# Four rearrangements in a hybrid attention, mLSTM and expert kernel: a slab loaded in four pieces, query products moved forward, shares listed in split operands, and two unit splits moved forward

**Profile.** One profiled execution on the slowest core, in us unless ns is written; L12 is line 12 of the kernel. 1 busy time (PEld: TensorE's weight loads), 2 busy tenths in 40 slices (PEclk: granted clock), 3 DMA queues, 4 the chain that ended last, 5 costly groups with the idle time before them and its releaser, 6 DMA issues.

```text
span 2187.1 us, 29917 instructions
## 1 busy us (share of the span) xinstructions
PE 2128.7 (97%) x9668; PEld 1654.2 (76%) x9668; DVE 1556.3 (71%) x1675; ACT 1326.2 (61%) x1621; POOL 404.8 (19%) x414
## 2 busy tenths in 40 slices
PE   6999899999999999999899999999999999999998
PEld 6888677776667888888767777777777777777776
DVE  6777444754444334335689999999999999999986
ACT  5565443443323433224378888878888788888884
POOL 3333100201231000001211213212112222122210
PEclk9999999999999999999799999999999999999999
DMA  4110232320112343335699999999999999999993
GB/s 192 58 58 29 96 116 77 140 70 29 49 39 96 96 135 110 121 96 163 234 348 382 386 395 383 388 395 384 391 382 384 395 385 387 384 384 389 390 385 116
DMA packets 87096, 516.01 MB, mean 236 GB/s; under 512 B 13125, under 2 KB 14149, under 8 KB 36265
## 3 DMA queue, kind: packets, MB, share of 16 engines
q1 hardware_dynamic: 79448, 498.30, 59.5%
q0 software_dynamic: 7296, 16.79, 3.3%
q10 hardware_dynamic: 288, 0.09, 0.0%
HBM read 504.91 MB, written 19.40 MB: 240 GB/s over the span
## 4 chain that ended last, share of the span: by engine, by line
PE 49%; DVE 1%; DMA 0%; ACT 0%; issue 0%; POOL 0%; POOLq 0%; DVEq 0%; ACTq 0%
PE bank L2276 9%; PE bank L2278 8%; PE bank L2277 8%; PE bank L2269 8%; PE bank L2270 8%; PE bank L2311 4%; PE bank L2298 1%; PE bank L2287 1%; PE bank L2360 1%; DVE moe_lo L2259 1%; DMA out<-y_daT 0%; PE bank L2347 0%; DVE y_daT L2336 0%; ACT moe_hi L2252 0%; PE bank L2349 0%
## 5 line engine op out<-in xcount | busy, mean ns | idle before, releaser
L2259 DVE TENSOR_TENSOR moe_lo<-moe_raw,moe_hi 128x2048 fp32r<-128x2048 f32 x382 | 855.5, 2285 | 7.1 <-ACT moe_hi L2252 5.4
L2252 ACT ACTIVATE moe_hi<-moe_raw 128x2048 fp32r<-128x2048 f32 x380 | 723.6, 1914 | 62.6 <-PE bank L2278 54.3
L173 ACT ACTIVATE unit_hi<-unit_raw 128x1024 fp32r<-128x1024 f32 x116 | 122.2, 1059 | 241.1 <-DMA unit_raw<-in_w_units 235.0
L179 DVE TENSOR_TENSOR unit_lo<-unit_raw,unit_hi 128x1024 fp32r<-128x1024 f32 x116 | 145.3, 1258 | 162.3 <-ACT unit_hi L173 161.7
L2489 POOL DMA_INDIRECT out<-moe_y,moe_LS x32 | 107.5, 3360 | 681.2 <-ACT moe_y L2453 681.2
L2276 PE MATMUL bank<-moe_hi,moe_XTh 128*128 128x512 f32 x540 | 215.9, 400 | 0.0
L2278 PE MATMUL bank<-moe_hi,moe_XTl 128*128 128x512 f32 x540 | 211.5, 392 | 0.0
L2277 PE MATMUL bank<-moe_lo,moe_XTh 128*128 128x512 f32 x540 | 211.0, 391 | 0.0
L2269 PE MATMUL bank<-moe_hi,moe_XTh 128*128 128x512 f32 x480 | 194.4, 405 | 2.7 <-DVE moe_lo L2259 2.7
L2270 PE MATMUL bank<-moe_lo,moe_XTh 128*128 128x512 f32 x480 | 190.7, 397 | 0.0
L2276 PEld LDWEIGHTS bank<-moe_hi,moe_XTh 128*128 128x128 f32 x540 | 101.6, 188 | 43.6 <-issue 24.3
(11 more groups left out here) (408 smaller groups left out, 4351.2 us busy)
## 6 DMA issues: line engine op xcount, KB each, us to landing
moe_raw<-in_w_moe SPq DMA_DIRECT2D x384, 1024.0 KB, 7.6
unit_raw<-in_w_units SPq DMA_DIRECT2D x116, 512.0 KB, 3.6
da_slab<-in_w_qkv SPq DMA_DIRECT2D x8, 1536.0 KB, 6.7
y_caT<-in_x SPq DMA_DIRECT2D x4, 512.0 KB, 6.0
yda_d<-y_daT SPq DMA_DIRECT2D x1, 2048.0 KB, 6.3
y_daT<-in_blocks_qk SPq DMA_DIRECT2D x1, 2048.0 KB, 11.3
y_daT<-yda_d SPq DMA_DIRECT2D x1, 2048.0 KB, 8.1
y_daT<-in_x SPq DMA_DIRECT2D x1, 2048.0 KB, 8.4
```

The source lines that it names most:

```text
L173: K.nc.scalar.activation(K.whi[:, i, :], K.wraw[:, i, :], ACT.Copy).then_inc(K.s_whi, 1)
L179: K.nc.vector.tensor_tensor(K.wlo[:, i, :], K.wraw[:, i, :], K.whi[:, i, :].bitcast(F32), ALU.subtract).then_inc(K.s_wlo, 1)
L2252: nc.scalar.activation(HI[ring(n, pos)][:], RAW[pos][:], ACT.Copy).then_inc(s_hi, 1)
L2259: nc.vector.tensor_tensor(LO[pos][:], RAW[pos][:], HI[ring(n, pos)][:].bitcast(F32), ALU.subtract).then_inc(s_lo, 1)
```

**Old kernel.**

| | us |
|---|---|
| time before, median of 3 (lowest, highest) | 2190.43 (2186.09, 2191.0) |
| profiled execution, its own time | 2188.8 |
| its span | 2187.1 |
| TensorE busy | 2128.7 (97% of the span) |
| VectorE, ScalarE, GpSimd busy | 1556.3, 1326.2, 404.8 |
| one product of 128x512 in the experts, busy; start to start at the full clock | 0.39; 0.23 |
| granted TensorE clock, mean; at 1060 to 1080 us | 0.984; 0.50 |

**Reference program.**

```python
# SEQ 512, D_MODEL 1024, 8 differential-attention heads, 4 cross-attention heads,
# 32 experts, top 4, D_FF 1024, everything in float32
def reference(x, mem, ...):
    xn = rms_norm(x, attn_norm_g)
    da_q, da_k, da_v, ml_x, ml_z, ca_q, gate_pre = split_cols(xn @ w_in, IN_SIZES)
    y_da = diff_attention(da_q, da_k, da_v, ...)
    y_ml = mlstm_branch(ml_x, ml_z, ...)
    y_ca = memory_cross_attention(ca_q, mem, ...)
    g = sigmoid(gate_pre + b_gate)
    mix = g[0] * (y_da @ w_branch_da) + g[1] * (y_ml @ w_branch_ml) + g[2] * (y_ca @ w_branch_ca)
    h = x + mix @ w_out
    return h + moe_ffn(rms_norm(h, ffn_norm_g), ...)

def moe_ffn(xn, ...):
    top_v, top_i = top_k(xn @ router_w + router_b, 4); top_w = softmax(top_v)
    # each expert: its tokens are gathered, then
    #   gate, up = x @ w_gate_up + b_gate_up, clamped;  a = (up + 1) * gate * sigmoid(1.702 * gate)
    #   y = (a @ w_down + b_down) * share, added to the token's row
```

**Patch.** The first weight slab is loaded by four transfers of two of its eight parts each, and ScalarE waits for each piece before it splits it. The products of the query's first unit with the first two tiles of x (twelve products) are made ahead of the last head's `turn_on` instead of in the next stage. The shares are split into high and low parts (one ScalarE copy and one VectorE subtraction for each half of the tokens), and listed by products of 64 columns with both parts side by side, which VectorE adds at the end. The high and low parts of the second expert's first two units are made ahead of the wait for the store instead of behind it.

```diff
--- before
+++ after
...
+    s_piece = [K.sem(f"prep_slab{i}") for i in range(3)] + [K.s_daw[0]]
...
     def _(sp):
         for t in range(TT):
             sp.dma_start(x_sb[:, t, :], A["x"][t * P:(t + 1) * P, :]).then_inc(s_in[t], 16)
-        sp.dma_start(K.da_slab[0][:], A["w_qkv"][0]).then_inc(K.s_daw[0], 16)
+        for i in range(4):
+            sp.dma_start(K.da_slab[0][:, 2 * i:2 * i + 2, :], A["w_qkv"][0][:, 2 * i:2 * i + 2, :]).then_inc(s_piece[i], 16)
         sp.dma_start(K.rope[:], A["rope"]).then_inc(s_rope, 16)
         sp.dma_start(K.dag[:], A["dag"]).then_inc(s_rope, 16)
         sp.dma_start(K.lam[:], A["lam"]).then_inc(s_rope, 16)
...
         act.dma_start(K.cols[:], A["cols"]).then_inc(s_const, 16)
         for t in range(TT):
             square(act, t, x_sb[:, t, :])
-        act.wait_ge(K.s_daw[0], 16)
         for i in range(4):
+            act.wait_ge(s_piece[i], 16)
             nc.scalar.activation(K.da_shi[0][:, 2 * i:2 * i + 2, :].rearrange("p k n -> p (k n)"),
                                  K.da_slab[0][:, 2 * i:2 * i + 2, :].rearrange("p k n -> p (k n)"),
                                  ACT.Copy).then_inc(K.s_slab_hi, 1)
...
                 mm = nc.tensor.matmul(pj[t][:], K.memL[:, k, x], K.whi[:, u, w], start=False, stop=(k == KT - 1))
             if t == 1:
                 mm.then_inc(s_ku, 1)
+
+        def ca_query(h, t):
+
+            if t == 0:
+                pe.wait_ge(K.s_wlo, 5)
+                pe.wait_ge(s_exp, START + h * 8 + 6)
+            for j in range(2):
+                w, x = slice(j * 512, (j + 1) * 512), slice(t * P, (t + 1) * P)
+                nc.tensor.matmul(Sb[0][t][:], K.xnH[:, j, x], K.whi[:, 0, w], start=(j == 0), stop=False)
+                nc.tensor.matmul(Sb[0][t][:], K.xnH[:, j, x], K.wlo[:, 0, w], start=False, stop=False)
+                nc.tensor.matmul(Sb[0][t][:], K.xnL[:, j, x], K.whi[:, 0, w], start=False, stop=False)
 
         def turn_qk(n, i, first=False):
             if i < TT - 1:
...
                 scores(h + 1, 1 - par, 1)
             if more2:
                 proj(h + 2, par, 0, BACK)
+            if not more:
+                ca_query(h, 0)
+                ca_query(h, 1)
             turn_on(h)
 
         proj(0, 0, 0)
...
                     pe.wait_ge(s_rowA, NR * n + 2)
             pe.wait_ge(K.s_wlo, q * 4 + i + 1)
             H, L = (K.xnH, K.xnL) if what == "q" else (K.memH, K.memL)
-            for t in range(tiles):
+            for t in range(2 if what == "q" and n == i == 0 else 0, tiles):
                 for j in range(2):
                     k, w, x = 2 * i + j, slice(j * 512, (j + 1) * 512), slice(t * P, (t + 1) * P)
                     out = K.banks[bank + t][:]
...
     RS = rt("told_shares", 3072, 16 * NE)[:].rearrange("p (k t e) -> p k t e", k=TOPK, t=TT)
+    R2 = rt("told_split", 1024, 16 * 2 * NE, R32)[:].rearrange("p (k t f e) -> p k t f e", k=TOPK, t=TT, f=2)
...
 
         def listed_shares():
             for h in range(2):
-                pe.wait_ge(s_rw, h + 1)
+                pe.wait_ge(s_rl, h + 1)
                 for k in range(TOPK):
                     for t in range(2):
-                        mm = nc.tensor.matmul(K.banks[7][:, 0:NE], G[h][:, k, t, :].bitcast(F32), RS[:, k, 2 * h + t],
+                        mm = nc.tensor.matmul(K.banks[7][:, 0:2 * NE], G[h][:, k, t, :],
+                                              R2[:, k, 2 * h + t].rearrange("p f e -> p (f e)"),
                                               start=(h + k + t == 0), stop=(h == 1 and k == TOPK - 1 and t == 1))
             mm.then_inc(s_ls, 1)
 
...
             nc.scalar.activation(ex[:, :, H[h]], ex[:, :, H[h]], ACT.Exp).then_inc(s_exd, 1)
             if h == 0:
                 moe_hi(3)
+        act.wait_ge(s_lg, TT)
+        for h in range(2):
+            act.wait_ge(s_rw, h + 1)
+            nc.scalar.activation(R2[:, :, H[h], 0, :], RS[:, :, H[h]], ACT.Copy).then_inc(s_rh, 1)
         act.wait_ge(s_cbT, 1)
         nc.scalar.activation(K.combT[:], K.banks[4][0:3 * NE, :], ACT.Copy).then_inc(s_ch, 1)
 
...
         spots(1)
         told_shares(0)
 
+        def told_rest(h):
+            dve.wait_ge(s_rh, h + 1)
+            nc.vector.tensor_tensor(R2[:, :, H[h], 1, :], RS[:, :, H[h]], R2[:, :, H[h], 0, :].bitcast(F32),
+                                    ALU.subtract).then_inc(s_rl, 1)
+
         tok, one = K.banks[3][:, 0:NE], K.banks[3][:, NE:2 * NE]
         into = lambda f: K.first[:, :, f]
         dve.wait_ge(s_li, 2)
         chain(nc.vector.tensor_scalar(rb2[:], one, -float(FAR), float(FAR), ALU.mult, ALU.add))
         nc.vector.tensor_tensor(into(0), tok, rb2[:], ALU.add).then_inc(s_first, 1)
         told_shares(1)
+        told_rest(0)
 
         dve.wait_ge(s_pos, 3)
         nc.vector.scalar_tensor_tensor(keys[:], K.banks[2][0:NE, NE:2 * NE], 64.0, tie, ALU.mult, ALU.add)
...
         chain(nc.vector.tensor_scalar(above[:], keys[:], key[:], None, ALU.is_gt))
         chain(nc.vector.tensor_reduce(rank[:], above[:], AX, ALU.add))
         nc.vector.tensor_scalar(seated[:], seat, rank[:], None, ALU.is_equal).then_inc(s_seat, 1)
+        told_rest(1)
         chain(nc.vector.tensor_scalar(less[:], rank[:], NBIG - 0.5, float(P - NS), ALU.is_gt, ALU.mult))
         nc.vector.tensor_scalar(K.orec[:].rearrange("p (b f) -> p b f", f=2)[:, :, 1], orow, less[:], None, ALU.subtract)
         chain(nc.vector.tensor_tensor(cnt[:], cnt[:], less[:], ALU.add))
...
         dve.wait_ge(s_seated, 1)
         nc.vector.tensor_copy(K.order[:], K.banks[6][0:1, 0:NE])
         dve.wait_ge(s_ls, 1)
-        nc.vector.tensor_copy(into(2).bitcast(F32), K.banks[7][:, 0:NE]).then_inc(s_first, 1)
+        chain(nc.vector.tensor_copy(rb2[:], K.banks[7][:, 0:NE]))
+        nc.vector.tensor_tensor(into(2).bitcast(F32), K.banks[7][:, NE:2 * NE], rb2[:], ALU.add).then_inc(s_first, 1)
         dve.wait_ge(s_ch, 1)
         nc.vector.tensor_tensor(K.combT[2 * NE:3 * NE, :], K.banks[4][2 * NE:3 * NE, :], K.combT[2 * NE:3 * NE, :].bitcast(F32),
                                 ALU.subtract)
...
             silu(act, 0, 0, count(0, 1))
             hi(act, 0, 10)
             hi(act, 0, 11)
+            for pos in range(2):
+                hi(act, 1, pos)
             act.wait_ge(K.s_acc, 16)
             keep_x_hi(act, 1, 1, SMALL[0])
             keep_a_hi(act, 0, 0, None)
-            for pos in range(2):
-                hi(act, 1, pos)
             silu(act, 0, 1, count(0, 9))
             for pos in range(2, 5):
                 hi(act, 1, pos)
...
             lo(dve, 0, 10)
             swiglu(dve, 0, 0, count(0, 3))
             lo(dve, 0, 11)
+            for pos in range(2):
+                lo(dve, 1, pos)
             keep_x_lo(dve, 1, 1, SMALL[0])
             keep_a_lo(dve, 0, 0)
-            for pos in range(4):
+            for pos in range(2, 4):
                 lo(dve, 1, pos)
             with dve.Fori(0, PAIRS - 1) as it:
                 pair(it, turn)
```

More of the change, by code:

```diff
@@ L1678, in stage_mix @@
     (s_wx, s_xhi, s_xlo, s_c, s_ss, s_rs, s_hn, s_hd, s_tr, s_trk, s_lg, s_ind, s_pos, s_ex, s_exd, s_rw, s_oh, s_li,
-     s_first, s_nb, s_off, s_cb, s_cbT, s_b1, s_bh, s_mhi, s_mlo, s_seat, s_seated, s_rg, s_tk, s_ls, s_dh, s_dl, s_ch) = (K.sem("rt_" + n) for n in (
+     s_first, s_nb, s_off, s_cb, s_cbT, s_b1, s_bh, s_mhi, s_mlo, s_seat, s_seated, s_rg, s_tk, s_ls, s_dh, s_dl, s_ch, s_rh, s_rl) = (K.sem("rt_" + n) for n in (
          "out_units", "out_units_hi", "out_units_lo", "const", "sumsq", "rstd", "hn", "hn_stored", "hnT", "hnT_kept",
@@ L1682, in stage_mix @@
          "shares", "sharesT", "bias_up", "bias_hi", "moe_hi", "moe_lo", "seat", "seated", "router_gain", "told_tokens",
-         "listed_shares", "bias_down_hi", "bias_down_lo", "shares_hi"))
+         "listed_shares", "bias_down_hi", "bias_down_lo", "shares_hi", "told_hi", "told_lo"))
     CONSTS = 16 * 17
```

**Predicted.** The prediction took TensorE, busy for 97% of the span, to bound the kernel. Gains of 1.3, 2.3, 1.2 and 3.7 us sum to 8.5; 2190.4 less 8.5 is 2182 us, range 2176 to 2188.

**Effect.** The edit saved 0.59% of the run time.

The kernel took 2176.6 us (median of five runs, 2172.54 to 2178.28) against 2188.07 us (2186.09 to 2191.0) of the kernel before beside it. The ratio is 0.9941, with a 95% interval of 0.9925 to 0.9957: 12.9 us sooner by the ratio, between 9 and 16. The ratio is estimated from all runs of both kernels, so it need not equal that of the two medians, which lie 11.5 us apart.

What follows compares the result with a forecast made beforehand.

Steps and rivals of the forecast that it cites:

- The query products: TensorE's 2.9 us wait for the last head's output takes twelve products of some 2.8 us; 2.3 us gained.
- The slab in pieces: At the start, VectorE's 1.33 us idle before the low parts goes, so the first product comes 1.3 us sooner.
- The shares: Shares' products take 3.8 us instead of 7.04; after the split's added operations and VectorE's longer tail, 1.2 us gained.
- The unit splits: In the experts' stage, splits made during ScalarE's store wait shorten TensorE waits of 2.7 and 2.5 us; 3.7 us gained.
- way to a slower result: Shares' and query products wait longer, only the expert part gains, experts' clock stays low: about 2198 us; slower given 0.06.

**Why the prediction was right in direction and too small.**

The main cause of the measured outcome is that the twelve query products filled a wait of TensorE that cost nearly twice its length: with this part alone the kernel was 5.7 us faster (3.5 to 7.7), the greatest of the four parts, out of 12.9 us (9 to 16) of the whole.

The prediction counted 8.5 us, 2182 us from 2190.4, and the kernel took 2176.6, inside its range of 2176 to 2188 us but close to the fast end. Of the 5.4 us between the two, 2.3 are that the kernel before took 2188.07 us beside the new one and not 2190.4; the rest is that the change was worth more than 8.5 us. Part by part:

- **The query products: counted 2.3 us, measured 5.2 in the trace and 5.7 in the runs.** This is the term that was mis-sized. The prediction counted the twelve products' own 2.8 us, less 0.5 for a low part that might come late. It took the wait of 2.9 us, in which TensorE waits for the last head's output, as worth its length at most and left out the clock, although the same trace had the granted clock at 0.66 from 250 to 260 us. In the kernel before, TensorE stood idle for 2.91 us, made four transposes, stood idle for another 1.85 us at the change of stage, and then ran its first products with starts 0.43 us apart, at 1.2 GHz, before the step fell to 0.23 us, at 2.4 GHz. The clock, at 1.00 until then, fell in the second of these waits; in one of the three traces without this part it fell in the first. With the twelve products in the first wait, the idle times are 0.17 and 1.86 us and the clock stays at 1.00. When the products were made in the wait and thrown away, so that TensorE did more work and not less, the way from the head's transposes to cross attention's first product with the memory was still 2.46 us shorter (24.34 us, before 26.80) and the kernel 3.1 us faster (1.1 to 5.0): that is the clock's share by itself. With the products moved and not made again it was 21.64 us; these other 2.70 us are the twelve products' own time. The 0.5 us held back were not needed: VectorE had the low part ready, and the transposes waited only 0.17 us.
- **The slab in pieces: counted 1.3 us, seen 1.5 to 1.8.** VectorE's low parts follow its scaling of x without the 1.33 us of waiting. Five traces without it have the first product with the slab at 19.28 to 19.55 us, the one with it at 17.79. That was read from traces alone; the part was not run by itself.
- **The shares: counted 1.2 us, measured 1.76 to the experts' start, and with this part alone 2.0 (0 to 4.2) in the runs.** The sixteen products took 3.62 us against the 3.8 counted. Of the 3.2 us saved the prediction gave 2.0 back, by estimate, for the split ahead of the products and for VectorE's longer tail behind them. The split cost a wait of 1.8 us; the tail cost nothing, with 5.19 us from the end of these products to the experts' start and 5.18 before. After that the clock rose about 0.6 to 1.2 us sooner in the experts' stage in both traces with this part; that this is its doing is argued from six executions, two of them with this part, and not shown.
- **The unit splits: counted 3.7 us, measured 2.5 in the kernel after.** The prediction had the next splits and the gated product (an expert's `a`) come sooner by the 3.72 us that ScalarE no longer spends behind the store. That was so: from one transposes of a gated product to the next it is 13.69 us (1101.63 - 1087.94), before 17.33 (1119.02 - 1101.69), 3.6 us less. But the prediction took these out of two TensorE waits, 2.7 and 2.5 us, for the unit's low part and for the gated product, and TensorE's waits fell only by 1.9: the first went, the second grew to 3.4, because TensorE reached it sooner and the gated product still hangs on splits that ScalarE makes after the store has landed. The rest of the gain is products between the waits that had run at half the clock. Behind the longer wait the clock falls again, and eight products and the folded one run slowly; so 0.7 us are given back by the start of the first folded product (the product that adds the two halves of a bank's rows), which leaves 2.9, and 0.4 more by its end, since its pair of products took 1.47 us instead of 1.07. Alone, the splits brought 2.0 us (-0.2 to 3.9), which the runs don't tell from nothing; the traces, from a first gated product's transposes to that folded one, give 17.78 and 18.57 us with the splits moved and 20.25 to 21.66 without.

By the traces the parts come to 1.5 + 5.1 + 1.8 + 1.0 + 2.5 = 11.9 us, where the 1.0 is the sooner clock at the experts' start; the runs of the three parts alone and the slab's 1.5 come to 5.7 + 2.0 + 2.0 + 1.5 = 11.2. Both lie in the measured range. Most of the 3.4 us by which 11.9 exceeds the predicted 8.5 is the 2.5 us of clock behind the query products.

The prediction's way to a slower result was that products which now wait for VectorE lengthen the gaps, and that the half clock lasts some 25 us longer at the experts' start. Its 2198 us is about 1 us under its own terms: 25 us at half the clock cost 12.5, which with the 3.7 gained gives 2199. Nothing of it came: the router's end was 1.76 us shorter, and the clock at the experts' start did not rise later.

Two statements of the Trainium skill bear on this. Its page "TensorE: Matmul & The Clock Gate", section "HAM oscillation — how this bites in real kernels", tells that a wait between bursts of products can put the clock down, so that the next burst starts slow; the traces agree, with 0.66 behind the wait and 1.00 without it. The same page, section "Wait — 56ns, not 53.3ns?", gives 426.7 and 215.7 ns from start to start for 512 columns at the two clocks; the trace agrees at the lower, with 0.43 us, and shows 0.23 at the higher.

**What to carry to other kernels.**

When a wait of the busiest engine is to be priced, look at the granted clock in the stretch behind it as well as at its length: here a wait of 2.9 us was worth 5.2 when useful products were moved into it, and 2.5 when the products were thrown away. Two waits with little work between them are best looked at together, and the one into which independent work can be moved is the one to fill: here filling the first kept the clock at 1.00 through the second, which stayed as long as it was (1.84 to 1.86 us). Read which arrival ends a wait before counting its length as gained: moving 3.7 us of splits ahead of a wait for a store took 3.3 us off ScalarE's wait (8.87 to 5.61), but only 1.9 off TensorE's, since what TensorE waited for still came behind the store.

**What the runs showed of the hardware.**

- The idle time of 1.84 to 1.86 us at the change of stage left the clock at 1.00 in the three kernels with the query products ahead of it; in the three without, which had 2.91 or 2.92 us of idle time and four transposes before it, the clock from 250 to 260 us was 0.66, 0.66 and 0.50.
- The clock's cost from 400 to 1000 us, in the mLSTM stage and the mixing, where no part of the change acts, varied from 5.1 to 10.2 us between six profiled executions. A difference of a few us between two profiles can be that alone, and needs several runs.
- A float32 product of 32 columns is recorded as two products, 0.22 us apart (32 records in 7.04 us), and a rounded product of 64 columns as one, also about 0.23 us apart (16 in 3.62 us), both at the low clock (granted 0.50): listing twice the columns in rounded form took half the time.
